# The input projection of a decoder layer: a plain first group, eight chunk buffers, and loads issued earlier

## The chip, the cores and the metric

The kernel runs on one core of a Trainium2 chip. The metric is the device time of one execution in microseconds (us). Engines: PE is TensorE's matmul side, PEld its weight loads, DVE is VectorE, ACT is ScalarE, POOL is GpSimd, SP is SyncE, which here issues the DMAs. Operands of the large products are split into a high and a low part (fp32r), so each step of a product is three matmuls.

## What is computed

One decoder layer in float32, with 2048 tokens of width 1024. The part that matters is its first step:

```python
mod = jax.nn.silu(c) @ w_ada[layer] + b_ada[layer]
sh_m, sc_m, gt_m, sh_f, sc_f, gt_f = jnp.split(mod, 6, axis=-1)
h = _rmsnorm(x, g_pre_mix[layer]) * (1.0 + sc_m[:, None]) + sh_m[:, None]
proj = h @ w_in        # inside _token_mixer; w_in is 1024 x 4864
```

Attention and pooling, a merge, an output projection and a mixture of experts follow. The change does not touch them.

## The kernel before

`project` (line 81) computes the modulation, the normalised and modulated tokens, and `proj`, transposed: 38 tiles of 128 output channels by 2048 tokens. The tiles are taken in 19 pairs, and the tokens in two halves of 1024. Pair by half gives 38 groups, g = 0 to 37: the first 19 are the first half. A group is a 256 x 1024 result, made as a 2 by 2 block product by a Winograd form with seven block products instead of eight (`NP` = 7). Each block product is 4 steps of contraction by three matmuls (high by high, high by low, low by high: lines 599, 601, 602), so 12 matmuls of 128x512, and a group has 84. The seven right-hand blocks come from the tokens: R11, R21, R22 and the four combinations T1 to T4, with R12 only inside them. Their high halves are written by ACT (`right_high`, line 443) and their low halves by DVE (`right_low`, line 718), one time per half of the tokens. The left blocks come from the weights: DVE makes four sums per group (`left_sums`, line 726), ACT the high halves (`left_high`, line 451), GpSimd the low halves (`left_low`, line 561). Results are taken out of PSUM by ACT (`take_t`, `take_c11`) and DVE (`take_u2` to `take_c12`). Each engine runs its own list in program order and waits on semaphores; so does SP.

The start. SP loads `w_ada` for the first modulation in eight chunks of 1 MB into three buffers (`ada`, `RING` = 3), so that chunk k waits for chunk k-3 to be added (line 324); tokens 0 to 3 (tiles of 128 tokens) go behind chunk 3 (`X_FIRST`), tokens 4 to 7 behind the first weights. DVE adds each chunk, scaled, to an accumulator (`add_chunk`, line 694), and scales the token tiles by the reciprocal root (lines 687, 692); ACT makes square and root (`mean_square`, line 425). TensorE sums the accumulator over the partitions with 32 one-column matmuls (line 643), `modulation` gives shift and scale (708), TensorE transposes the tokens in 16 steps of four (`turn`, line 610), and the evictions apply shift and scale (435, 715). The first eight steps are the first 512 tokens, R11 and R21, the others R12 and R22. Group 0 does product 0 and product 2 between the turns and the others when T1 to T4 are there.

The middle. In groups 1 to 4 the tokens of the second half are turned as well (`hp_turn`, line 622, and `turned_even`, `turned_odd`) and stored to `half_vars`. In groups 6 to 8 their T1 to T4 are made in four pieces (`make_t`, line 810): SP loads a piece into `w_rest`, DVE makes it, SP stores it and loads the next. In groups 9 to 16 the other 4096 columns of `w_ada` are added, one chunk of 2 MB a group, on DVE (line 889). Ahead of group 17 (`ROW_GROUP`) 32 one-column matmuls sum them (line 669); DVE finishes the modulation in group 17 and copies its rows in group 18 (line 905). `stage_high` and `stage_low` bring the seven right-hand blocks of the second half in during group 18 and into 19, from `load_stage` (line 291). In groups 20 to 33 two tiles of later weights a group are cut into halves (`cut_later`, ACT, line 486; `cut_low`, GpSimd, line 567; stored by SP, line 296), loaded by `load_later` (line 286) in the group that cuts them. In groups 22 to 29 DVE also makes the window means of the pooling branch (`window_mean`, line 781).

## Time and profile before

| | us |
|---|---|
| three runs of the kernel | 2446.75, 2448.61, 2457.27 |
| median | 2448.61 |
| the profiled execution | 2444.88 |
| its span in the profile | 2443.2 |
| PE busy | 2250.8 (92%) |
| DVE, ACT, POOL busy | 1503.8, 1186.1, 775.6 |
| mean granted clock of TensorE, share of full | 0.967 |

A granted clock of 1.00 is 2.4 GHz, 0.5 is 1.2 GHz. The projection stage ends at about 870 us. In a row of the timeline come the start in us, the duration, engine, line, operation and tiles, and in brackets the idle time of that engine just before it and who ended it. Idle time matters where the engine is TensorE, or where TensorE later waits for that engine.

### The profile page before, as it was taken

How to read it: one execution, taken by the hardware profiler on the slowest of the kernel's cores; microseconds unless marked ns; L12 is line 12 of the kernel's file. 1: busy time of each engine (PE TensorE's matmuls, PEld its weight loads, DVE VectorE, ACT ScalarE, POOL GpSimd, SP SyncE). 2: the span in 40 equal slices, each digit the busy share in tenths (PEclk: the TensorE clock that was granted, in tenths of full speed). 3: DMA queues.
4: the chain of work that ended last, by engine and by line, in shares of the span. 5: the costliest groups of instructions: out<-in, count | busy, mean ns of one | idle time of the engine just before them, and what ended most of it. 6: DMA issues, size and time to landing. Idle time of an engine off the chain costs nothing. (4 is left out here: it accounts for less than half of the span.)

```text
span 2443.2 us, 40525 instructions
## 1 busy us (share of the span) xinstructions
PE 2250.8 (92%) x13011; PEld 1927.1 (79%) x13012; DVE 1503.8 (62%) x1987; ACT 1186.1 (49%) x1977; POOL 775.6 (32%) x602
## 2 busy tenths in 40 slices
PE   2799999999999989989989976989999999999995
PEld 2687888787778878867778865988999999999992
DVE  7655765445673368857724457886866385646645
ACT  3442322433333246754432215886866485756745
POOL 1444565465566431000045522211212121122120
PEclk8899999899999999999999987999999999999998
DMA  6256666558776254458865437999998497878987
GB/s 241 93 184 206 223 206 224 191 184 271 241 262 240 108 195 168 140 192 283 255 204 164 139 117 240 354 354 292 354 312 285 121 352 242 271 238 255 289 268 292
DMA packets 360910, 565.04 MB, mean 231 GB/s; under 512 B 49680, under 2 KB 265344, under 8 KB 356352
## 3 DMA queue, kind: packets, MB, share of 16 engines
q1 hardware_dynamic: 338224, 481.77, 57.8%
q0 software_dynamic: 18000, 65.54, 10.4%
q10 hardware_dynamic: 4608, 16.78, 1.7%
q8 instruction: 38, 0.62, 0.1%
q14 instruction: 40, 0.33, 0.0%
HBM read 421.18 MB, written 142.82 MB: 231 GB/s over the span
## 5 line engine op out<-in xcount | busy, mean ns | idle before, releaser
L599 PE MATMUL proj_psum<-proj_v,proj_l_hi 128*128 128x512 f32 x1064 | 427.5, 402 | 46.1 <-DVE proj_v L720 20.7
L2241 PE MATMUL moe_p_gu<-moe_hi_gu,moe_xT_hi 128*128 128x256 f32 x1504 | 427.0, 284 | 1.5 <-DVE moe_xT_lo L2403 1.5
L2242 PE MATMUL moe_p_gu<-moe_lo_gu,moe_xT_hi 128*128 128x256 f32 x1504 | 422.7, 281 | 0.0
L602 PE MATMUL proj_psum<-proj_v,proj_l_lo 128*128 128x512 f32 x1064 | 422.7, 397 | 0.0
L2243 PE MATMUL moe_p_gu<-moe_hi_gu,moe_xT_lo 128*128 128x256 f32 x1504 | 422.7, 281 | 0.0
L601 PE MATMUL proj_psum<-proj_v,proj_l_hi 128*128 128x512 f32 x1064 | 421.9, 397 | 0.0
L2151 DVE TENSOR_TENSOR moe_lo_gu<-raw_gu,moe_hi_gu 128x1024 fp32r<-128x1024 f32 x256 | 302.9, 1223 | 45.6 <-ACT moe_hi_gu L2145 45.6
L2241 PEld LDWEIGHTS moe_p_gu<-moe_hi_gu,moe_xT_hi 128*128 128x128 f32 x1504 | 284.7, 189 | 3.8 <-issue 1.9
L2242 PEld LDWEIGHTS moe_p_gu<-moe_lo_gu,moe_xT_hi 128*128 128x128 f32 x1504 | 284.9, 189 | 2.1
L2243 PEld LDWEIGHTS moe_p_gu<-moe_hi_gu,moe_xT_lo 128*128 128x128 f32 x1504 | 284.7, 189 | 0.0
L599 PEld LDWEIGHTS proj_psum<-proj_v,proj_l_hi 128*128 128x128 f32 x1064 | 203.4, 191 | 97.8 <-issue 31.9
L564 POOL TENSOR_TENSOR proj_l_lo<-proj_l_sum,proj_l_hi 128x512 fp32r<-128x512 f32 x152 | 237.6, 1564 | 134.1 <-ACT proj_l_hi L423 134.0
L2145 ACT ACTIVATE moe_hi_gu<-raw_gu 128x1024 fp32r<-128x1024 f32 x256 | 255.9, 1052 | 9.0 <-SPq L2163 9.0
L602 PEld LDWEIGHTS proj_psum<-proj_v,proj_l_lo 128*128 128x128 f32 x1064 | 203.0, 191 | 46.1
L601 PEld LDWEIGHTS proj_psum<-proj_v,proj_l_hi 128*128 128x128 f32 x1064 | 203.6, 191 | 44.1
L564 POOL TENSOR_TENSOR proj_l_lo<-proj_raw,proj_l_hi 128x512 fp32r<-128x512 f32 x114 | 168.0, 1473 | 211.2 <-ACT proj_l_hi L423 211.2
L2201 POOL DMA_INDIRECT y_sum<-moe_ys,moe_place x47 | 93.3, 1985 | 269.2 <-ACT moe_ys L2358 269.2
L2241 PE MATMUL moe_p_y<-moe_hi_d,moe_hT_hi 128*128 128x512 f32 x376 | 160.7, 427 | 0.0
L2194 POOL COPY moe_row<-slot_rows 128x1 int32 (+1 forms) x49 | 24.1, 492 | 407.9 <-PE moe_p_turn L2233 407.9
L423 ACT ACTIVATE proj_l_hi<-proj_l_sum 128x512 fp32r<-128x512 f32 x152 | 95.2, 627 | 118.2 <-PE proj_psum L602 110.6
L423 ACT ACTIVATE proj_l_hi<-proj_raw 128x512 fp32r<-128x512 f32 x114 | 71.8, 630 | 165.0 <-PE proj_psum L602 165.0
L2151 DVE TENSOR_TENSOR moe_lo_d<-raw_d,moe_hi_d 128x1024 fp32r<-128x1024 f32 x128 | 148.2, 1211 | 2.7 <-ACT moe_hi_d L2145 2.7
(347 smaller groups left out, 4292.0 us busy)
## 6 DMA issues: line engine op xcount, KB each, us to landing
raw_gu<-in_w_exp_gate SPq DMA_DIRECT2D x256, 256.0 KB, 6.1
raw_gu<-in_w_exp_up SPq DMA_DIRECT2D x256, 256.0 KB, 7.2
raw_d<-in_w_exp_down SPq DMA_DIRECT2D x128, 512.0 KB, 10.2
proj_raw<-in_w_in SPq DMA_DIRECT2D x38, 1024.0 KB, 7.4
projected<-proj_out SPq DMA_DIRECT2D x76, 512.0 KB, 3.6
proj_w_rest<-in_w_ada SPq DMA_DIRECT2D x8, 2048.0 KB, 10.1
y_sum<-proj_w_rest SPq DMA_DIRECT2D x20, 512.0 KB, 3.6
proj_ada<-in_w_ada SPq DMA_DIRECT2D x8, 1024.0 KB, 6.3
```

Source lines behind the costliest of these rows:

```text
L423: copy = lambda dst, src: nc.scalar.activation(dst, src, ACT.Copy)
L564: pool.tensor_tensor(l_lo[:, SLOT[i], :, :], left_block(g, i), l_hi[:, SLOT[i], :, :], ALU.subtract).then_inc(l_ready, 1)
L599: pe.matmul(bank, l_hi[:, slot, k, :], v_hi(i)[:, k, :], start=(k == 0 and not again), stop=False, skip_group_check=again)
L601: pe.matmul(bank, l_hi[:, slot, k, :], v_lo(i)[:, k, :], start=False, stop=False, skip_group_check=again)
L602: mm = pe.matmul(bank, l_lo[:, slot, k, :], v_hi(i)[:, k, :], start=False, stop=(k == HK - 1), skip_group_check=again)
L2145: nc.scalar.activation(hi_part(g), raw_part(g), ACT.Copy).then_inc(hi_ready[g], 1)
L2151: dve.tensor_tensor(lo_part(g), raw_part(g), hi_part(g), ALU.subtract).then_inc(lo_ready[g], 1)
L2194: pool.tensor_copy(row[:, :], slot_rows[:, ds(b, 1)]).then_inc(row_ready, 1)
L2201: pool.indirect_dma_start(out=y_sum, out_offset=bass.IndirectOffsetOnAxis(ap=rows[:, 0:1], axis=0), in_=ys[:, :], in_offset=None, compute_ ...
L2241: pe.matmul(bank, x_hi, w_hi, start=first, stop=False)
L2242: pe.matmul(bank, x_hi, w_lo, start=False, stop=False)
L2243: return pe.matmul(bank, x_lo, w_hi, start=False, stop=last)
```

## The change

Tokens 0 to 3 are loaded behind chunk 2, tokens 4 to 7 behind chunk 5, and each of the eight chunks has a buffer of its own, so no chunk waits. ACT takes over the scaling of all eight token tiles. Group 0 is done as eight plain block products (`multiply_plain`), 96 matmuls, with R11, R21, R12 and R22 alone; group 1 is then the first in Winograd form. ACT takes results and high halves in a new order, DVE makes the high half of R21, and T1 to T4 are made after both halves of R12 and R22. The turns of the second half's tokens move from groups 1 to 4 to groups 2 to 5. The pieces of T1 to T4 move to groups 7 and 8, are made in place, and have two sets of buffers; each is loaded earlier. The 32 one-column matmuls of the last modulation stand in sixes behind the products of group 17, the transposes of its rows behind product 1 of group 18. Blocks 0 and 1 of the second half are loaded ahead of these sums. `load_later` is issued for the group after.

```diff
-    COLS, RING = 2 * D, 3
+    COLS = 2 * D
...
-    X_FIRST = 3
-    TURNED_FIRST, T_FIRST, ADA_FIRST, ROW_GROUP, CUT_FIRST, ZERO_FIRST, POOL_FIRST, QK_GROUP = 1, 6, 9, 17, 20, 21, 22, 32
+    X_FIRST, X_NEXT = 2, 5
+    TURNED_FIRST, T_FIRST, ADA_FIRST, ROW_GROUP, CUT_FIRST, ZERO_FIRST, POOL_FIRST, QK_GROUP = 2, 7, 9, 17, 20, 21, 22, 32
...
-    FIRST_ORDER = (0, 2, 1, 3, 4, 5, 6)
-    TURN_BANK = (1, 2, 3, 4, 5, 6, 0, 7, 1, 2, 3, 4, 5, 6, 7, 1)
-    FREED_BY = {8: 0, 9: 1, 10: 2, 11: 3, 12: 4, 13: 5, 14: 7, 15: 8}
+    PLAIN = ((0, R11, 0, True, False), (1, R11, 2, True, False), (2, R21, 0, False, True), (3, R21, 2, False, True),
+             (0, R12, 4, True, False), (1, R12, 3, True, False), (2, R22, 4, False, True), (3, R22, 3, False, True))
+    SLOT_FREE, C11_AT, C21_AT, C12_AT, C22_AT = (4, 5, 6, 7), 2, 3, 6, 7
+    TURN_BANK = (1, 2, 3, 4, 5, 6, 0, 7, 1, 5, 6, 7, 3, 4, 1, 5)
+    FREED_BY = {8: 0, 9: 4, 10: 5, 11: 7, 12: 2, 13: 3, 14: 8, 15: 9}
+    BY_ACT = (1, 3, 9, 11, 13, 15)
...
-        return ((0,), (1,)) if g == T_FIRST else ((2,), ()) if g == T_FIRST + 1 else ((3,), ()) if g == T_FIRST + 2 else ((), ())
+        return ((0,), (1,)) if g == T_FIRST else ((2, 3), ()) if g == T_FIRST + 1 else ((), ())
...
+        chunk = [ada[:, 0, :], ada[:, 1, :], ada[:, 2, :], w_rest[:, 0:2 * D], w_rest[:, ds(2 * D, 2 * D)], first_qk[:, 0, :],
+                 first_qk[:, 1, :], out[:, 0, :]]
...
-            return by_rows(first_qk[:, i % 4, :]) if i % 4 < 2 else by_rows(w_rest[:, ds((i % 4 - 2) * 2 * D, 2 * D)])
+            return by_rows(first_qk[:, i % 4 - 2, :]) if i % 4 >= 2 else by_rows(w_rest[:, ds(i % 4 * 2 * D, 2 * D)])
...
+                    if kk >= 2:
+                        sp.wait_ge(t_stored, 64 * (kk - 1))
                     for b, v in enumerate(PIECES):
-                        sp.dma_start(piece_in(b), half_vars[v, kk]).then_inc(t_loaded, 16)
+                        sp.dma_start(piece(kk, b), half_vars[v, kk]).then_inc(t_loaded[kk % 2], 16)
...
-                    if k >= RING:
-                        sp.wait_ge(chunk_used, k - RING + 1)
-                    sp.dma_start(ada[:, k % RING, :], ada_in[:, k, 0:COLS]).then_inc(chunk_loaded[k % RING], 16)
-                    if k == X_FIRST:
+                    sp.dma_start(chunk[k], ada_in[:, k, 0:COLS]).then_inc(chunk_loaded[k], 16)
+                    if k in (X_FIRST, X_NEXT):
                         for t in range(4):
-                            load_x(t)
+                            load_x(t if k == X_FIRST else 4 + t)
...
                 load_raw(0)
-                for t in range(4, KD):
-                    load_x(t)
...
-                        load_pieces(kk + 1)
+                        load_pieces(kk + 2)
...
                         load_pieces(0)
+                        load_pieces(1)
                     for kk in t_pieces(g)[0]:
                         store_made(kk)
-                        if kk < 3:
-                            load_pieces(kk + 1)
+                        if kk == 0:
+                            load_pieces(2)
...
                     if g == ROW_GROUP:
+                        sp.wait_ge(rest_used, KD + 1)
+                        load_stage(0)
+                        load_stage(1)
                         sp.wait_ge(rest_summed, 1)
-                        for i in range(4):
-                            load_stage(i)
+                        load_stage(2)
+                        load_stage(3)
                     if g == ROW_GROUP + 1:
                         sp.wait_ge(final_ready, 1)
...
                     if g == PAIRS - 1:
                         for i in range(4, NP):
                             load_stage(i)
-                    for n in later_of(g):
+                    if g == CUT_FIRST - 1:
+                        sp.wait_ge(r_ready[T4], 2)
+                    for n in later_of(g + 1):
                         load_later(n)
...
-                for t in range(4):
-                    mean_square(t)
+                for first in (0, 4):
+                    for t in range(first, first + 4):
+                        mean_square(t)
+                    for t in range(first, first + 4):
+                        scale_x(t)
                 evict(1)
                 evict(3)
-                act.wait_ge(by_dve, 2)
-                act.wait_ge(by_act, 2)
+                all_evicted(act, range(4))
                 right_high(R11, early_block[R11])
-                evict(5)
-                evict(7)
-                for i in range(4):
-                    left_high(0, i)
-                act.wait_ge(by_dve, 4)
-                act.wait_ge(by_act, 4)
-                right_high(R21, early_block[R21])
-                for t in range(4, KD):
-                    mean_square(t)
-                take_t(0)
+                plain_left_high(0)
+                plain_left_high(1)
+                for n in range(2, 4):
+                    plain_left_high(n)
+                act.wait_ge(l_hi_ready, 4)
+                act.sem_inc(l_hi_ready, NP - 4)
                 for step in (9, 11, 13, 15):
                     evict(step)
-                left_high(0, 4)
-                act.wait_ge(by_dve, 8)
-                act.wait_ge(by_act, 8)
+                all_evicted(act, range(12))
+                right_high(R12, early_block[R12])
+                all_evicted(act, range(16))
+                right_high(R22, early_block[R22])
+                plain_take(C11_AT, 0, 0, 0, c11_taken)
+                plain_take(C21_AT, 2, 1, 0, c21_taken)
                 act.wait_ge(blocks_ready, 3)
                 right_high(T2, early_block[T2])
-                take_c11(0)
+                left_high(1, 0)
+                left_high(1, 1)
                 right_high(T3, early_block[T3])
+                left_high(1, 2)
+                plain_take(C12_AT, 4, 0, 1, w_taken)
+                left_high(1, 3)
+                plain_take(C22_AT, 3, 1, 1, z_taken)
+                act.wait_ge(c11_taken, 1)
+                act.wait_ge(c21_taken, 1)
+                act.wait_ge(w_taken, 1)
+                act.wait_ge(z_taken, 1)
+                act.sem_inc(tile_ready, 1)
+                act.sem_inc(t_taken, 1)
+                right_high(T1, early_block[T1])
                 act.wait_ge(blocks_ready, 4)
+                take_t(1)
+                left_high(1, 4)
                 right_high(T4, early_block[T4])
-                right_high(T1, early_block[T1])
-                right_high(R22, early_block[R22])
-                for g in range(GROUPS):
...
+                def multiply_plain(n):
+                    slot, right, bank, first, last = PLAIN[n]
+                    pe.wait_ge(l_ready, slot + 1)
+                    pe.wait_ge(r_ready[right], 1)
+                    for k in range(HK):
+                        pe.matmul(psum[:, bank, :], l_hi[:, slot, k, :], v_hi(right)[:, k, :], start=(k == 0 and first), stop=False)
+                        pe.matmul(psum[:, bank, :], l_hi[:, slot, k, :], v_lo(right)[:, k, :], start=False, stop=False)
+                        mm = pe.matmul(psum[:, bank, :], l_lo[:, slot, k, :], v_hi(right)[:, k, :], start=False,
+                                       stop=(k == HK - 1 and last))
+                    if n != 1:
+                        mm.then_inc(multiplied, 1)
...
+                all_evicted(pe, (2, 6))
+                for step in range(8, 14):
                     turn(step)
-                multiply(0, 2, True)
-                for step in range(12, 16):
+                multiply_plain(0)
+                for step in range(14, 16):
                     turn(step)
-                for i in FIRST_ORDER[2:]:
-                    multiply(0, i, True)
+                multiply_plain(1)
+                multiply_plain(2)
+                multiply_plain(3)
+                all_evicted(pe, (13,))
+                multiply_plain(4)
+                all_evicted(pe, (12,))
+                for n in range(5, 8):
+                    multiply_plain(n)
+                group(1, 1)
                 for g in range(TURNED_FIRST, TURNED_FIRST + 4):
                     for i in range(NP):
-                        multiply(g, i, False)
+                        multiply(g, i)
                         if 2 <= i < 6:
                             hp_turn(g - TURNED_FIRST, i - 2)
                 with pe.Fori(TURNED_FIRST + 4, ROW_GROUP - 1) as g:
...
                 group(ROW_GROUP - 1)
-                pe.wait_ge(rest_used, KD + 1)
-                for n in range(4 * KD):
-                    mm = pe.matmul(rest_sums[:, n:n + 1], acc[:, ds(n * P, P)], ones[:, :], start=True, stop=True)
-                mm.then_inc(rest_summed, 1)
-                group(ROW_GROUP)
-                pe.wait_ge(mod_ready, 4)
-                pe.transpose(final_rows, mod_final[:, :], ident[:, :]).then_inc(final_turned, 1)
-                with pe.Fori(ROW_GROUP + 1, PAIRS) as g:
-                    group(g)
-                group(PAIRS, True)
+                per = -(-4 * KD // (NP - 1))
+                for i in range(NP):
+                    multiply(ROW_GROUP, i)
+                    if i == 0:
+                        pe.wait_ge(rest_used, KD + 1)
+                    for n in range(per * i, min(per * (i + 1), 4 * KD)):
+                        mm = pe.matmul(rest_sums[:, n:n + 1], acc[:, ds(n * P, P)], ones[:, :], start=True, stop=True)
+                        if n == 4 * KD - 1:
+                            mm.then_inc(rest_summed, 1)
+                assert PAIRS == ROW_GROUP + 2
+                for i in range(NP):
+                    multiply(ROW_GROUP + 1, i)
+                    if i == 1:
+                        pe.wait_ge(mod_ready, 4)
+                        pe.transpose(final_rows, mod_final[:, :], ident[:, :]).then_inc(final_turned, 1)
+                group(PAIRS, 2)
...
+                    a, b, c_, d = (piece(kk, n) for n in range(4))
+                    dve.wait_ge(t_loaded[kk % 2], 64 * (kk // 2 + 1))
+                    chain.link(tt(a, c_, a, ALU.subtract))
+                    tt(c_, d, c_, ALU.subtract)
+                    chain.link(tt(d, d, a, ALU.subtract))
+                    chain.link(tt(b, b, d, ALU.subtract))
...
                 for t in range(4):
                     reciprocal(t)
-                    scale_x(t)
-                for k in range(KD - 2, KD):
-                    add_chunk(k)
+                add_chunk(KD - 2)
+                for t in range(4, KD):
+                    reciprocal(t)
+                add_chunk(KD - 1)
                 dve.wait_ge(mod_taken, 1)
                 modulation(0)
                 evict(0)
                 evict(2)
                 modulation(1)
-                evict(4)
-                evict(6)
-                left_sums(0)
+                for step in range(4, 8):
+                    evict(step)
                 right_low(R11, early_block[R11], 0)
+                dve.wait_ge(by_dve, evicted_by(7))
+                dve.tensor_copy(v_hi(R21), early_block[R21]).then_inc(v_hi_ready[R21], 1)
                 right_low(R21, early_block[R21], 0)
-                for t in range(4, KD):
-                    reciprocal(t)
-                    scale_x(t)
                 for step in (8, 10, 12, 14):
                     evict(step)
-                dve.wait_ge(by_dve, 8)
-                dve.wait_ge(by_act, 8)
-                dve.wait_ge(r_ready[R11], 1)
+                right_low(R12, early_block[R12], 0)
+                right_low(R22, early_block[R22], 0)
                 tt(early_block[T3], early_block[R22], early_block[R12], ALU.subtract).then_inc(blocks_ready, 1)
                 tt(early_block[T1], early_block[R12], early_block[R11], ALU.subtract).then_inc(blocks_ready, 1)
                 dve.wait_ge(blocks_ready, 2)
                 tt(early_block[T2], early_block[R22], early_block[T1], ALU.subtract).then_inc(blocks_ready, 1)
-                dve.wait_ge(blocks_ready, 3)
-                dve.wait_ge(r_ready[R21], 1)
-                tt(early_block[T4], early_block[R21], early_block[T2], ALU.subtract).then_inc(blocks_ready, 1)
+                dve.sem_inc(s_ready, 4)
+                left_sums(1)
                 right_low(T2, early_block[T2], 0)
                 right_low(T3, early_block[T3], 0)
-                take_u2(0)
+                tt(early_block[T4], early_block[R21], early_block[T2], ALU.subtract).then_inc(blocks_ready, 1)
+                dve.sem_inc(u2_taken, 1)
+                dve.sem_inc(u3_taken, 1)
+                take_u2(1)
                 right_low(T4, early_block[T4], 0)
                 right_low(T1, early_block[T1], 0)
-                right_low(R22, early_block[R22], 0)
-                for g in range(GROUPS):
-                    if g and g != PAIRS:
+                for g in range(1, GROUPS):
```

## Rows read from the trace of the kernel before

**Rows 1.** Windows: stretch, us, busy time (count) of each engine, clock, DMA share, GB/s

```profile
240.00:280.00 40.00, 40.00 (x176) 32.81 (x176) 28.48 (x32) 12.05 (x19) 19.88 (x15) 1.00 0.74 248
...
51.00:101.00 50.00, 32.30 (x128) 25.72 (x129) 40.39 (x33) 22.41 (x30) 19.36 (x8) 0.75 0.13 42
...
200.00:245.00 45.00, 41.50 (x175) 33.62 (x175) 25.82 (x31) 12.21 (x19) 20.84 (x15) 0.96 0.54 187
...
411.00:455.00 44.00, 43.07 (x193) 36.77 (x192) 17.24 (x25) 7.08 (x12) 15.10 (x10) 0.84 0.51 187
...
557.00:735.00 178.00, 163.81 (x689) 130.81 (x689) 113.76 (x123) 56.17 (x91) 108.40 (x75) 0.97 0.80 263
```

**Rows 2.** Timeline of TensorE, two matmuls in a row at half clock

```profile
53.18 0.63 PE L601 MATMUL proj_psum<-proj_v,proj_l_hi 128*128 128x512 f32 x1
...
53.61 0.63 PE L602 MATMUL proj_psum<-proj_v,proj_l_lo 128*128 128x512 f32 x1
```

**Rows 3.** Timeline of the first 42 us, up to the first scale

```profile
20.84 1.04 ACT L429 ACTIVATE proj_cut<-proj_x_early 128x1024 f32<-128x1024 f32 x1
...
22.21 1.04 ACT L429 ACTIVATE proj_cut<-proj_x_early 128x1024 f32<-128x1024 f32 x1
...
24.41 4.82 DVE L698 SCALAR_TENSOR_TENSOR proj_ada<-proj_ada,proj_act_c 128x2048 f32<-128x2048 f32 x2 [5.23 <-DMA proj_ada<-in_w_ada]
...
32.69 4.80 DVE L698 SCALAR_TENSOR_TENSOR proj_ada<-proj_ada,proj_act_c 128x2048 f32<-128x2048 f32 x2
...
38.00 3.71 PE L643 MATMUL proj_psum<-proj_ones,proj_ada 128*128 128x1 f32 x32
...
40.29 0.16 DVE L708 SCALAR_TENSOR_TENSOR proj_scale<-proj_scale,proj_cols 128x4 f32<-128x4 f32 x1
```

**Rows 4.** Timeline of TensorE, first matmuls of products 1 and 6 of group 0

```profile
80.37 0.76 PE L599 MATMUL proj_psum<-proj_v,proj_l_hi 128*128 128x512 f32 x1 [13.53 <-DVE proj_v L720]
...
95.52 0.47 PE L599 MATMUL proj_psum<-proj_v,proj_l_hi 128*128 128x512 f32 x1 [0.30 <-DVE proj_v L720]
```

**Rows 5.** Windows: the DMA queue in the chunks' time

```profile
14.00:27.00 13.00, 0.00 (x0) 0.00 (x0) 7.38 (x5) 6.73 (x13) 0.00 (x0) 1.00 1.02 420
```

**Rows 6.** Timeline of DVE, operations alone and beside GpSimd

```profile
29.44 0.75 DVE L692 TENSOR_SCALAR proj_x_early<-proj_x_early,proj_rstd 128x1024 f32<-128x1024 f32 x1
...
51.12 3.36 DVE L720 TENSOR_TENSOR proj_v<-proj_out,proj_v 128x2048 fp32r<-128x2048 f32 x1
...
54.59 1.59 DVE L692 TENSOR_SCALAR proj_x_early<-proj_x_early,proj_rstd 128x1024 f32<-128x1024 f32 x1
...
73.41 2.29 DVE L862 TENSOR_TENSOR first_qk<-first_qk,proj_w_rest 128x2048 f32<-128x2048 f32 x1
```

**Rows 7.** Timeline of group 7, DVE and TensorE

```profile
228.87 0.69 DVE L816 TENSOR_TENSOR proj_w_rest<-proj_w_rest 128x512 f32<-128x512 f32 x1 [3.05 <-DMA proj_w_rest<-half_vars]
...
233.01 0.76 PE L599 MATMUL proj_psum<-proj_v,proj_l_hi 128*128 128x512 f32 x1 [3.50 <-DVE proj_out L743]
```

**Rows 8.** Timeline of TensorE, the sums ahead of group 17

```profile
421.28 11.49 PE L669 MATMUL proj_psum<-proj_ones,first_qk 128*128 128x1 f32 x64 [0.93 <-DVE first_qk L889]
```

**Rows 9.** Timeline of groups 18 and 19, DVE and TensorE

```profile
470.95 0.27 DVE L905 COPY proj_rows<-proj_psum 32x128 f32<-32x128 f32 x1
...
485.42 0.77 PE L599 MATMUL proj_psum<-proj_v,proj_l_hi 128*128 128x512 f32 x1 [5.56 <-ACT proj_out L423]
```

**Rows 10.** TensorE from 557 us on: group of line 599, and two of its waits

```profile
L599 PE MATMUL proj_psum<-proj_v,proj_l_hi 128*128 128x512 f32 x230 | 92.9, 404 | 14.2 <-POOL proj_l_lo L564 11.3 <-DVE proj_out L743 2.8
...
601.71 0.80 PE L599 MATMUL proj_psum<-proj_v,proj_l_hi 128*128 128x512 f32 x1 [2.91 <-POOL proj_l_lo L564]
...
721.77 0.47 PE L599 MATMUL proj_psum<-proj_v,proj_l_hi 128*128 128x512 f32 x1 [1.89 <-DVE proj_out L743]
```

**Rows 11.** ACT in group 26, and DMA issues from 556 us on (count, KB, median landing)

```profile
644.71 0.63 ACT L490 ACTIVATE proj_cut<-proj_w_rest 128x512 fp32r<-128x512 f32 x1 [11.84 <-DMA proj_w_rest<-in_w_out]
...
proj_w_rest<-in_w_out SPq DMA_DIRECT2D x10, 256.0 KB, 7.2
```

More of the change, by code:

```diff
@@ L141, in project @@
             x_early = early.enter_context(nc.sbuf_tensor("proj_x_early", [P, KD, D], F32))
-            ada = early.enter_context(nc.sbuf_tensor("proj_ada", [P, RING + 1, COLS], F32))
+            ada = early.enter_context(nc.sbuf_tensor("proj_ada", [P, 4, COLS], F32))
         v_late = [s.sb(f"v{i}", [P, 2, HK, BLK], F32R) for i in range(4)]
         v_soon = [s.sb(f"v{i}", [P, 2, HK, BLK], F32R) for i in range(4, NP)]
-        v_of = dict(zip((T2, T4, T3, T1, R11, R21, R22), v_late + v_soon))
+        v_of = dict(zip((T2, T4, T3, T1, R11, R21, R22, R12), v_late + v_soon + v_late[3:]))
         v_hi = lambda i: v_of[i][:, 0, :, :]
@@ L204, in turn_of, with evicted_by, all_evicted @@
             return c, k, early_block[block][:, k % HK, :]
+        def evicted_by(step):
+            return sum((n in BY_ACT) == (step in BY_ACT) for n in range(step + 1))
+        def all_evicted(eng, steps):
+            for on, sem in ((True, by_act), (False, by_dve)):
+                last = [n for n in steps if (n in BY_ACT) == on]
+                if last:
+                    eng.wait_ge(sem, evicted_by(last[-1]))
         def x_half(t):
@@ L216, in hp_bank @@
             return psum[:, SPARE + step % 3, :].rearrange("p (k c) -> p k c", c=2 * P)
-        piece_in = lambda b: w_rest[:, ds(b * BLK, BLK)]
-        piece_out = lambda b: w_rest[:, ds(2 * D + b * BLK, BLK)]
-        PIECES, MADE = (R11, R21, R12, R22), (T1, T2, T3, T4)
+        piece = lambda kk, b: w_rest[:, ds(kk % 2 * 2 * D + b * BLK, BLK)]
+        PIECES, MADE = (R11, R21, R12, R22), (T1, T4, T3, T2)
         def left(g, u, kh):
@@ L477, in turned_odd @@
                         if step == 1:
[L478 removed]
+                            act.wait_ge(r_ready[R22 if q % 2 else T4], 1)
                             if q >= 2:
@@ L594, in multiply @@
                         pe.wait_ge(u2_taken, g + 1)
-                    elif not (isinstance(g, int) and g == 0):
+                    else:
                         pe.wait_ge({0: c11_taken, 1: u3_taken, 4: c21_taken, 5: z_taken, 6: w_taken}[i], g)
```

102 lines of the change are left out of this document (53 added, 49 removed).

## The prediction

> **What bounds the kernel now.** The diff touches one stage, the projection (until about 870 us), where TensorE is the engine that is nearly always busy. So time is won only where it waits, runs at its lower clock, or does work that can go. I read the windows first. A steady stretch, 240 to 280 us, does 176 matmuls in 40 us, 0.227 us each [rows 1]: a group of 84 takes 19.1 us. Against this stand 51 to 101 us (128 in 50 us) and 557 to 735 us (689 in 178) [rows 1]. The timeline then shows where each wait lies and who ended it, and the same instructions at half clock follow each other after 0.43 us [rows 2]. I number groups from 0. The sum has five terms.
>
> **A, the start.** Before: DVE adds chunks 4 and 5 until 29.2, scales four x tiles, adds chunks 6 and 7 from 32.7 to 37.5; TensorE sums the columns from 38.0, and the first scale is there at 40.45 (T0) [rows 3]. Product 1 of group 0 starts at 80.37 after a hole of 13.5 us: it needs T2, and so all sixteen turned tiles. The last product starts at 95.52 [rows 4], so group 1 starts at 98.3, 57.8 us after T0.
>
> After, T0: chunk 4 (7.3 MB into the queue before and after) is first used at 24.4; the 5.2 MB behind it at the steady 420 GB/s [rows 5] take 12.5 us, so the last chunk is usable at 36.9. That is not the last thing. DVE adds chunk 5 until about 29.3 and only then gives the reciprocals; ACT scales x tiles 0 to 3 (about 0.95 each, as its square of the same size takes 1.04) until 33.5, and only then takes squares and roots of tiles 4 to 7, 1.37 each by the starts of two squares, until 39.0 [rows 3]. DVE, in order, waits for them ahead of the add of chunk 7 (2.4): it ends at 41.6 instead of 37.5. So T0 is 44.2, a loss of 3.7. Ends: 2 and 5.
>
> The Trainium skill, "DMA: Bandwidth & Descriptors", "Where 436 GB/s comes from", has the memory side bind transfers at about 358 GB/s; this trace shows 420 [rows 5], and the measurement decides. By the page's figure the last chunk would come an estimated 2 us later, at the same time as the roots, and the result would stay.
>
> After, from T0, in us behind it: DVE evicts six tiles until 4.8 and makes the low half of R11 in 3.36, beside GpSimd [rows 6], until 8.2. TensorE turns tiles 6 to 13 until 9.4, does plain product 0 at half clock until about 14, then turns 14 and 15, which wait for an eviction that stands behind DVE's copy and low half of R21. The copy (128x2048) lies between 1.4 (by 0.75 for a one-input operation of half the size) and 3.2 (twice its 1.59 beside GpSimd) [rows 6]; I take 1.8, since GpSimd works beside it for a part. So R21 is done at 13.2, eviction 8 at 14, turn 15 at 15.4. From there plain products 1 to 7 need 7 x 2.75. ACT's and DVE's halves make R12 ready at 20.4 and R22 at 22.6, both ahead of their use (23.6 and 29). Group 0 ends at 34.6; its 12 matmuls more, 2.75 us, are in that. Then group 1 is the late one. On DVE follow three block differences (2.29 each [rows 6]), four left sums (2.5), the low halves of T2 and T3, the T4 block, u2, the low halves of T4 and T1, each 2.3 alone and 3.36 beside GpSimd, whose left lows stretch likewise. So GpSimd's left lows for products 0, 1 and 2 come at 35.2, 38.4 and 41.7, and T1 at 48; the products follow with gaps of 0.5 to 1 us, and group 1 ends at 56.3, at 100.5 us. Before it ended at 98.3 + 19.2 + 1.9 for its transposes = 119.4. These transposes move to group 5: the gain is 119.4 - 100.5 - 1.9 = 17.0. I take 16, for clock left at half a little longer. Ends: 9 (T0 5 late, half clock until the third product, 3.36 for each of DVE's steps) and 21 (no gap, T0 2 late).
>
> The rule of the Trainium skill, "GPSIMD Engine Reference", "Specifications", that GpSimd contends with DVE instructions that have two SBUF inputs or a two-port mode, speaks against moving the copy of R21 to DVE; the trace agrees, 2.29 alone against 3.36 us [rows 6].
>
> **B, the T blocks.** In group 7 DVE waits 3.05 us for pieces that are loaded only after the last are stored, u2 comes behind that, and TensorE idles 3.50 us [rows 7]; 200 to 245 us has a clock of 0.96, 1.8 us lost [rows 1]. After, two pieces are loaded a group ahead, so the second is at hand when group 7 ends. Pieces 2 and 3 are made together in the middle of group 8, under 5.5 us, which puts the result of product 4 some 3 us late; its next user, product 4 of the next group, is 16 us on. SP's waits for stores hold up the raw load behind them by a few us, of a group's cover. Gain 5.0; ends 2 and 5.3.
>
> **C, the sums of the last modulation.** 32 one-column matmuls (64 records) start after 0.93 us of idle and take 11.49 [rows 8]: 12.4. From 411 to 455 us the clock is 0.84, 14 us at half [rows 1]; less than 9 of these are in the sums, so group 17 pays about 2.4. At full clock half as many took 3.71 us [rows 3], so all take 7.4, in sixes behind products. Six last 1.4 us; an idle of 1.89 us left the clock up (the next matmul took 0.47), one of 2.91 did not (0.80) [rows 10]. So I take full clock: 14.8 - 7.4, less 0.1 for switching, is 7.3; ends 1 (all at half clock) and 8. The wait for the last addition gets a product of 2.75 us as cover, against 0.93.
>
> **D, the second half's blocks.** TensorE idles 5.56 us at 485.4, for an eviction that stands behind ACT's work on the last three blocks; SP loads these once DVE has copied the modulation rows at 470.95 [rows 9]. The diff loads the first two blocks earlier, but not these. Gain 0; ends 0 and 3.
>
> **E, the later weights.** 557 to 735 us: 14.2 us idle of TensorE, 11.3 for GpSimd and 2.8 for DVE [rows 10], and a clock of 0.97, 5.3 us lost [rows 1]: 19.5. In group 26 ACT waits 11.84 us for the weights with the next group's left blocks queued behind it; such loads take a median of 7.2 us [rows 11]. After, they are issued a group (19 us) ahead: the wait goes, and GpSimd's cut falls where it idles now. Late next is DVE, whose window means hold u2 behind the last product of groups 28 and 29, the 2.8 above. Part of it goes too, as the cut no longer runs beside them. The next wait of ACT is for the store of the last cut, issued some 4 us after it could be. I keep 2.5 back: gain 17; ends 8 and 19.5.
>
> The sum: 16 + 5 + 7.3 + 0 + 17 = 45.3. Against the profiled execution's 2444.9 this gives 2399.6. The median of the runs stands 3.7 above that execution, the lowest 1.9 above; I say 2402.
>
> **The rivals.** (1) The start gives little: T0 5 late, and DVE's pace of 3.36 sets group 1. For it: DVE is busy for 40.4 of the 50 us from 51 [rows 1], and all of that work stays; against: most of GpSimd's work lies elsewhere. A is 5: 2413. (2) E is held by DVE and by transfers: their share of 557 to 735 is 0.80 [rows 1] and becomes 0.88 with shorter groups, so landings grow towards 20 us. E is 7: 2412. (3) Slower: transfers become the bound of groups 22 to 33. A group moves 5.6 MB (263 GB/s over 21.3 us), 17 us of transfers at that share. It decides once they need over 19.4 us a group, and the kernel ends slower than before from 23.3 (46.6 us over twelve groups); at 24.5 it is 5.1 x 12 = 61: 2463. Against: nothing is added to what is moved. (4) The change doesn't do what it says: the one-column sums between products keep the clock at half in group 17, and the plain group stays at half clock: C and A at their lower ends, 2402 + 6 + 7 = 2415. (5) All upper ends: 2390.
>
> **How the numbers follow.** Forecast 0.58, (1) 0.13, (2) 0.12, (3) 0.03, (4) 0.05, (5) 0.05, several of these together with no more than 12 us gained 0.04. The range 2387 to 2421 holds the forecast with 8 either way, and (1), (2), (4), (5). A measurement tells about 0.5%, 12 us, from no change. Faster by over 0.5% (under 2436): 0.93; within: 0.04; slower: 0.03.
>
> **What would show it.** T0 near 44, with ACT's four squares ending just ahead of the last chunk's add; plain product 0 near T0 + 9; group 2 starting near 100; no idle over 1 us in groups 7 and 8; sums at 0.11 us a record; 5 to 6 us of idle before product 2 of group 19 as now; ACT without waits for weights, and under 3 us of idle in groups 23 to 30. Wrong would be: T0 past 46, a hole over 3 us in group 1, half clock in group 17, or ACT waiting for stores of cuts with TensorE behind it.

## The result, and the profile after

The changed kernel takes a median of 2428.81 us (2421.82 to 2433.23, 5 runs) against 2449.44 for the kernel before (2446.75 to 2457.27, 5 runs): a ratio of 0.9902, 95% interval 0.9877 to 0.9927. It is faster by about 21 us. The forecast was 2402, range 2387 to 2421, and was wrong: the time lies outside the range, and of the 45 us forecast less than half came.

The profiled execution took 2433.09 us, with a span of 2431.4. I cut the projection's stage at the starts of the first matmuls of its groups, in both profiles:

| us | before | after | forecast gain | measured gain |
|---|---|---|---|---|
| start of group 2; the gain less 1.9 for the transposes now in group 5 (A) | 119.4 | 102.6 | 16 | 14.9 |
| groups 6 to 9 (B) | 82.1 | 86.4 | 5 | -4.3 |
| groups 10 to 18 (C) | 189.6 | 182.3 | 7.3 | 7.3 |
| group 19 (D) | 27.2 | 28.0 | 0 | -0.8 |
| groups 20 to 30 (E) | 232.1 | 230.8 | 17 | 1.3 |
| end of the stage | 870.2 | 851.9 | 45.3 | 18.3 |

So three terms stand and two miss: E lacks 15.7 us and B 9.3, of 27.0 in all. The windows of the profile after (stretch, us, busy time and count of PE, PEld, DVE, ACT and POOL, clock, DMA share, GB/s), at the places of [rows 1]:

```profile
51.00:103.00 52.00, 48.49 (x214) 39.50 (x215) 46.23 (x32) 22.66 (x26) 28.34 (x12) 0.95 0.23 81
240.00:272.00 32.00, 27.01 (x109) 21.73 (x109) 23.80 (x23) 7.33 (x11) 12.47 (x9) 0.89 0.75 272
409.00:455.00 46.00, 46.00 (x236) 38.86 (x235) 25.80 (x30) 17.69 (x22) 24.82 (x15) 1.00 0.56 184
540.00:732.00 192.00, 179.35 (x755) 144.56 (x754) 132.04 (x131) 61.31 (x99) 120.88 (x81) 0.97 0.77 257
```

The start is dense now (214 matmuls in 52 us), group 17 runs without a gap at full clock, and the last line has hardly moved: 12.65 us idle of 192 and a clock of 0.97, where [rows 1] had 14.2 of 178 and 0.97. The second line is a new hole. The waits of TensorE up to 860 us (us in total, times, longest) say who ends the idle time:

```profile
...
PE proj_psum L663 <- DVE proj_out L819: 19.1, 6, 5.0
...
PE proj_psum L663 <- ACT proj_out L445: 5.7, 2, 5.4
...
PE proj_psum L707 <- DVE proj_ada L774: 2.6, 1, 2.6
PE proj_psum L735 <- DMA proj_rows<-in_g_post_ffn: 1.4, 1, 1.4
PE proj_psum L663 <- POOL proj_l_lo L612: 0.8, 3, 0.3
```

GpSimd, which ended 11.3 us in [rows 10], is down to 0.8; DVE at L819 stands in its place, with 12.3 us of its 19.1 between 540 and 740 us. L819 is u2, DVE's addition of product 2, and product 3 of the next group needs its bank back. This is term E as forecast up to "late next is DVE", and then not: DVE was late at once, by as much as GpSimd had been. Groups 29 and 30, on DVE, ACT and TensorE:

```profile
681.99 1.08 DVE L823 TENSOR_TENSOR proj_out<-proj_psum,proj_out 128x512 f32<-128x512 f32 x1 [4.76 <-PE proj_psum L666]
...
685.64 3.54 DVE L874 TENSOR_TENSOR first_qk<-first_qk 128x1039 f32<-128x1039 f32 x2
...
691.35 0.62 ACT L526 ACTIVATE proj_cut<-proj_w_rest 128x512 fp32r<-128x512 f32 x1
...
692.56 1.19 DVE L838 TENSOR_TENSOR proj_out<-proj_psum,proj_out 128x512 f32<-128x512 f32 x1
693.93 4.24 DVE L874 TENSOR_TENSOR first_qk<-first_qk 128x1033 f32<-128x1033 f32 x2 [0.19 <-DVE proj_out L838]
698.21 1.13 DVE L880 TENSOR_TENSOR first_qk<-first_qk,proj_inv 128x15 f32<-128x15 f32 x1
699.37 0.17 DVE L881 TENSOR_TENSOR first_qk<-first_qk 128x15 f32<-128x15 f32 x1
699.46 1.20 DVE L882 SCALAR_TENSOR_TENSOR first_qk<-first_qk 128x1009 f32<-128x1009 f32 x1
700.89 0.69 DVE L819 TENSOR_TENSOR proj_out<-proj_psum,proj_out 128x512 f32<-128x512 f32 x1 [0.23 <-DVE first_qk L882]
...
701.73 0.77 PE L663 MATMUL proj_psum<-proj_v,proj_l_hi 128*128 128x512 f32 x1 [3.29 <-DVE proj_out L819]
```

ACT makes the cut at 691.35 without having waited for its weights. But between DVE's last result of group 29 (L838) and u2 stand 7 us of window means: two sums, the head, the final. Product 3 starts after 3.29 us of idle, at half clock (0.77). At 681.99 the same DVE sat idle for 4.76 us, waiting for product 3: it has room in each group and spends it at the wrong place.

The hole of B, in groups 8 and 9:

```profile
241.78 0.68 DVE L889 TENSOR_TENSOR proj_w_rest<-proj_w_rest 128x512 f32<-128x512 f32 x1
...
246.78 0.69 DVE L889 TENSOR_TENSOR proj_w_rest<-proj_w_rest 128x512 f32<-128x512 f32 x1 [1.28 <-DMA proj_w_rest<-half_vars]
...
249.93 1.67 DVE L892 TENSOR_TENSOR proj_w_rest<-proj_w_rest 128x512 f32<-128x512 f32 x1
...
253.81 0.69 DVE L838 TENSOR_TENSOR proj_out<-proj_psum,proj_out 128x512 f32<-128x512 f32 x1
255.57 3.47 DVE L995 MEMSET first_qk<- 128x4096 f32 x1 [1.07 <-issue]
258.96 0.96 DVE L819 TENSOR_TENSOR proj_out<-proj_psum,proj_out 128x512 f32<-128x512 f32 x1
...
260.07 0.77 PE L663 MATMUL proj_psum<-proj_v,proj_l_hi 128*128 128x512 f32 x1 [4.99 <-DVE proj_out L819]
```

Pieces 2 and 3 of the T blocks hold DVE from 241.8 to 251.6, 9.8 us (the forecast had under 5.5); the results come late behind them, then the memset of the accumulator takes 3.47 us more, and u2 comes last. TensorE idles 4.99 us before product 3 of group 9. Piece 1 makes a smaller hole in group 8: it holds DVE from 230.47 to 234.53 us, behind the results of group 7 and ahead of u2, and TensorE idles 1.82 us at 235.59. Groups 6 to 9 last 19.2, 19.2, 21.3 and 26.6 us, where before they lasted 19.2, 24.4, 19.2 and 19.2.

The start, as in [rows 3]:

```profile
39.31 0.16 DVE L763 RECIPROCAL proj_rstd<-proj_root 128x1 f32<-128x1 f32 x1 [1.20 <-ACT proj_root L453]
39.39 2.35 DVE L774 SCALAR_TENSOR_TENSOR proj_ada<-proj_out,proj_act_c,proj_ada 128x2048 f32<-128x2048 f32 x1
41.89 6.12 PE L707 MATMUL proj_psum<-proj_ones,proj_ada 128*128 128x1 f32 x32 [2.64 <-DVE proj_ada L774]
44.96 0.16 DVE L784 SCALAR_TENSOR_TENSOR proj_scale<-proj_scale,proj_cols 128x4 f32<-128x4 f32 x1
```

The last root ends just ahead of the last chunk's add, and T0 is 45.12 (forecast 44.2). Plain product 0 starts at 54.64, T0 + 9.5.

### The profile page after: what moved, and what is told of

The parts are those of the page before. It is cut to its first block and busy times, and to the rows that moved or that the text cites. A ratio compares the mean times of both kernels' runs of the same rounds, so it can differ in the third digit from the quotient of the medians.

```text
span 2431.4 us, 40513 instructions
## 1 busy us (share of the span) xinstructions
PE 2258.7 (93%) x13023; PEld 1934.6 (80%) x13024; DVE 1508.2 (62%) x1973; ACT 1191.9 (49%) x1982; POOL 773.9 (32%) x599
## 5 line engine op out<-in xcount | busy, mean ns | idle before, releaser
L663 PE MATMUL proj_psum<-proj_v,proj_l_hi 128*128 128x512 f32 x1036 | 415.8, 401 | 25.7 <-DVE proj_out L819 19.1
L665 PE MATMUL proj_psum<-proj_v,proj_l_hi 128*128 128x512 f32 x1036 | 410.4, 396 | 0.0
L666 PE MATMUL proj_psum<-proj_v,proj_l_lo 128*128 128x512 f32 x1036 | 409.5, 395 | 0.0
L612 POOL TENSOR_TENSOR proj_l_lo<-proj_l_sum,proj_l_hi 128x512 fp32r<-128x512 f32 x148 | 231.3, 1564 | 126.0 <-ACT proj_l_hi L445 126.0
L663 PEld LDWEIGHTS proj_psum<-proj_v,proj_l_hi 128*128 128x128 f32 x1036 | 197.3, 190 | 74.0 <-issue 23.7
L666 PEld LDWEIGHTS proj_psum<-proj_v,proj_l_lo 128*128 128x128 f32 x1036 | 197.1, 190 | 45.8
L665 PEld LDWEIGHTS proj_psum<-proj_v,proj_l_hi 128*128 128x128 f32 x1036 | 197.5, 191 | 41.7
```

Of the source, the lines that this page charges most:

```text
L612: pool.tensor_tensor(l_lo[:, SLOT[i], :, :], left_block(g, i), l_hi[:, SLOT[i], :, :], ALU.subtract).then_inc(l_ready, 1)
L663: pe.matmul(bank, l_hi[:, slot, k, :], v_hi(i)[:, k, :], start=(k == 0 and not again), stop=False, skip_group_check=again)
L665: pe.matmul(bank, l_hi[:, slot, k, :], v_lo(i)[:, k, :], start=False, stop=False, skip_group_check=again)
L666: mm = pe.matmul(bank, l_lo[:, slot, k, :], v_hi(i)[:, k, :], start=False, stop=(k == HK - 1), skip_group_check=again)
```

## The experiments

My theory for E: TensorE has two paths of nearly the same length in groups 23 to 30, weights through ACT and GpSimd, and window means through DVE ahead of u2; taking one away gives little. The rival: the early weights bring nothing in themselves, because transfers or stores hold them. For B: the memset and the two pieces together hold u2. Each edit is to the changed kernel unless the kernel before is named, and the length of a stage is between the first matmuls of its groups, from one profiled execution each. Where the code of a stretch is the same in several of them, its length still differs: groups 20 to 30 take 229.4 to 230.8 us (the changed kernel, e4, e5, e8, e11), groups 6 to 9 take 86.4 to 88.0 where nothing there was edited, and group 2 starts at 101.4 to 103.8. Groups 31 to 37, in which TensorE hardly waits, take 137.4 us in the changed kernel and 134.7 to 135.1 in all its variants but e12, so an end of the stage that comes up to 2.7 us earlier says nothing.

**Both paths of E, apart and together.** e1 loads the later weights in their own group again; e7 is the kernel before with the loads a group ahead and nothing else.

```diff
# e1, SP
-                    if g == CUT_FIRST - 1:
+                    if g == CUT_FIRST:
...
-                    for n in later_of(g + 1):
+                    for n in later_of(g):
# e7, SP, in the kernel before
-                    for n in later_of(g):
+                    if g == CUT_FIRST - 1:
+                        sp.wait_ge(r_ready[R22], 2)
+                    for n in later_of(g + 1):
```

> The changed kernel with the later weights loaded again in the group that cuts them; all else as changed. By the forecast (the wait for the weights is what groups 20 to 30 lose) these groups take 17 us more than the 230.8 us of the changed kernel, and the whole 17 more. By the new theory (DVE, with u2 behind the window means, is a second path of nearly the same length) they take 229 to 236 us and the whole moves by no more than 5 us.

> The kernel before with one part alone: later weights loaded a group ahead. By the forecast 17 us less than before. New theory: groups 20 to 30 take 228 to 233 us against 232.1, the whole moves by 0 to 4 us.

e2 (the kernel before) and e3 (the changed kernel) cut the window means down to one short memset and one pass, in both alike; the result of the pooling is left out:

```diff
-                    for step in range(steps_of):
...
-                        chain.link(tt(dst[:, at:wide], src[:, at:wide], src[:, at - reach:wide - reach], ALU.add))
+                    if not later:
...
+                        chain.link(dve.memset(scan[result_of(n)][:, 16:16 + window], 0.0))
...
+                        chain.link(dve.tensor_scalar(made, raw_u, 1.0 / window, None, ALU.mult))
```

> The kernel before, with each window mean cut down to one multiplication and a small memset (the pooling result is left out); loads, stores and semaphores stay. New theory: DVE leaves the path, the wait for weights stays on it: groups 20 to 30 fall from 232.1 us to 225 to 230. Forecast's view (only weights matter): the same, minus the 2.8 us of TensorE idle that DVE ended.

> The changed kernel with the same cut-down window means. New theory: with DVE free the earlier loads now pay: groups 20 to 30 take about 213 us (11 at 19.2 to 19.6), 17 us less than the changed kernel, and 12 to 17 less than the kernel before with the same cut. If transfers were the second path instead, these groups stay above 225 us.

Groups 20 to 30, in us:

| | weights in their own group | a group ahead |
|---|---|---|
| window means as they are | before 232.1, e1 232.5 | after 230.8, e7 233.2 |
| window means cut down | e2 220.1 | e3 211.5 |

The early loads alone give nothing (232.1 to 233.2, 232.5 to 230.8), the short windows alone 12.0, both 20.6: eleven groups of 19.2. With DVE out of the way the same early loads are worth 8.6. e2 came out under the 225 to 230 expected, and so e3 gained 8.6 on it instead of 12 to 17. So my theory was half right. Above the 211.5 us of e3, late weights alone keep 8.6 us (e2), window means alone 19.3 (the changed kernel) to 21.7 (e7), both 20.6: the two paths overlap, but DVE's is the longer. It also lengthened the other: between 540 and 740 us GpSimd ended 11.3 us of TensorE's idle time in the kernel before and 5.9 in e2. The waits of TensorE from 540 to 740 us, of e1 first, then of e7:

```profile
PE proj_psum L663 <- POOL proj_l_lo L612: 12.5, 5, 5.7
PE proj_psum L663 <- DVE proj_out L819: 1.8, 1, 1.8
```

```profile
PE proj_psum L601 <- DVE proj_out L745: 13.5, 5, 3.3
PE proj_psum L601 <- ACT proj_out L425: 0.6, 1, 0.6
```

The idle time keeps its size and changes its owner, as it does where the second path is at least as long.

The early loads themselves lengthened that second path. The sums of the window means between 540 and 740 us (count, busy us in all, mean ns of one), in the kernel before and in e7, which differ in the loads alone:

```profile
L798 DVE TENSOR_TENSOR first_qk<-first_qk 128x1039 f32<-128x1039 f32 (+3 forms) x20 | 29.0, 1452 | 4.3 <-DMA first_qk<-projected 3.1 <-DVE proj_out L762 0.7
```

```profile
L800 DVE TENSOR_TENSOR first_qk<-first_qk 128x1039 f32<-128x1039 f32 (+3 forms) x20 | 37.1, 1853 | 5.1 <-DMA first_qk<-projected 4.0 <-DVE proj_out L764 0.7
```

The same 20 sums take 8.1 us longer. In the kernel before 13 of the 36 operations of the window means meet no operation of GpSimd, in e7 and in the changed kernel one. GpSimd, no longer held up by late weights, works beside them. How much of TensorE's wait this makes, no run takes apart.

The whole kernels: e1 0.9924 of before (0.9905 to 0.9944, median 2430.35), e7 0.9978 (0.9958 to 0.9999, 2446.24). e2 and e3 had 1.0025 (1.0006 to 1.0043) and 0.9922 (0.9903 to 0.9942), which says nothing of this, since the stages behind them work on other data: only the projection is read.

**Order, not load.** e6 removes no work: DVE finishes the window mean of a group behind u2 of the next.

```diff
+                    if pool_unit(g - 1):
+                        window_mean(g - 1, True)
...
-                    if pool_unit(g):
-                        window_mean(g, True)
```

> The changed kernel with the second part of each window mean moved behind u2 of the next group, into the 3 to 5 us in which DVE waits for product 3. If DVE's order is what makes u2 late, the idle before product 3 of groups 27, 29 and 30 goes and groups 20 to 30 take 216 to 224 us instead of 230.8. If DVE's load as such (about 20 us a group) or the store and load behind the window mean set the pace, they stay above 227.

Groups 20 to 30 take 215.0 us, 15.8 less, and the kernel 0.9871 of before (0.9847 to 0.9896, median 2416.39). That interval overlaps the changed kernel's (0.9877 to 0.9927), so the stage shows the gain and the whole does not by itself. The window of e6 in which the changed kernel lost 12.65 us:

```profile
540.00:732.00 192.00, 192.00 (x829) 155.77 (x829) 138.69 (x138) 67.27 (x109) 127.43 (x90) 1.00 0.84 278
```

TensorE has no gap and a clock of 1.00, while DVE is busier than in the changed kernel (138.69 against 132.04). The transfers carry 278 GB/s at a share of 0.84, so they did not bind, as rival 2 had it in part and rival 3 whole.

e12 joins e6's order with e1's loads, to see what the early loads are worth once DVE is out of the way.

> The changed kernel with the second part of the window means behind u2, but the later weights loaded in the group that cuts them. New theory: with DVE off the path the wait for the weights shows again: groups 20 to 30 take 222 to 228 us against 215.0 with the early loads and 232.5 without either. If the early loads count for nothing even then, they take 215.

248.9 us, far over what I expected, and the whole at 0.999 of before (0.9969 to 1.001, median 2450.52). In SP's order in group 27, counted from the group's first matmul, e1 issues the store of a window mean at 8.0 us, the next load of window data at 8.8 and the weights at 10.7; e12 issues them at 12.3, 12.7 and 14.0. In groups 27 to 30 the weights come 3.3 to 5.2 us later. The wait of ACT and the waits of TensorE from 540 to 740 us in e12:

```profile
630.36 0.63 ACT L526 ACTIVATE proj_cut<-proj_w_rest 128x512 fp32r<-128x512 f32 x1 [12.62 <-DMA proj_w_rest<-in_w_out]
```

```profile
PE proj_psum L663 <- POOL proj_l_lo L612: 25.3, 8, 6.3
```

The mean that DVE finishes later is stored later, and SP keeps the weights queued behind that store. So with the better order on DVE the early loads are worth 248.9 - 215.0 = 33.9 us; with the old one, 1.7, hardly more than two executions differ by. Of the 33.9, 16.4 (248.9 against e1's 232.5) is harm that the new order does only where the weights are queued behind that store. The change's fifth part was a good one that nothing could show alone.

**B, the memset and the pieces.** e4 moves the memset to group 6, e5 drops it (the first addition to the accumulator writes it).

```diff
# e4, DVE
-                    if g == ADA_FIRST - 1:
+                    if g == T_FIRST - 1:
+                        dve.wait_ge(h_stored, 32 * 4)
# e5, DVE
...
+                        else:
+                            dve.tensor_scalar(acc, w_rest[:, :], act_c[:, 0:1], None, ALU.mult).then_inc(rest_used, 1)
...
-                        dve.memset(acc, 0.0).then_inc(rest_used, 1)
+                        dve.sem_inc(rest_used, 1)
```

> The changed kernel with DVE's 3.5 us clearing of the modulation accumulator moved from the end of group 8 to the end of group 6, where DVE idles 4.4 us. If the clearing, behind two pieces made in group 8, is what makes u2 of group 9 late, group 9 falls from 26.6 us to 20 to 22 and the stage ends 4 to 6 us earlier. If the two pieces alone suffice to make it late, group 9 stays above 24.

> The changed kernel without that clearing: the first chunk is multiplied into the accumulator (one input) instead of added to zeros. Group 9 as in the run with the moved clearing or 1 us better (20 to 22 us), since also the first addition, 5.6 us, becomes 2.7 to 5; the stage ends 4 to 7 us earlier.

Groups 6 to 9 take 81.3 us in e4 and 83.6 in e5, against 86.4. Group 9 takes 20.0 in e4, as expected, and 23.8 in e5, where 20 to 22 was. But e4's groups 10 to 16 take 141.1 instead of 136.5, and 4.6 of its 5.1 us are gone. DVE's waits for the 2 MB chunks between 255 and 345 us, of the changed kernel and of e4:

```profile
DVE first_qk L961 <- DMA proj_w_rest<-in_w_ada: 8.9, 3, 4.5
```

```profile
DVE first_qk L961 <- DMA proj_w_rest<-in_w_ada: 15.1, 4, 5.6
```

DVE reaches the additions earlier, the chunks are not there yet, and in order it holds u2 until they are. In e4's groups 10 to 16 u2 ends 2.0 us of TensorE's idle time and GpSimd 2.8, so the chunks are shown for u2's part; the other is open. The whole: e4 0.9906 (0.9884 to 0.9928, median 2428.12), e5 0.9907 (0.9876 to 0.9938, 2424.41), neither distinguishable from the changed kernel. What the other part of group 9's loss in e5 is, the pieces by their length or by their place, I did not try apart.

**A, the roots ahead of the last chunk.** e8 adds the last chunk before the reciprocals of tiles 4 to 7, for which DVE waits.

```diff
+                add_chunk(KD - 1)
                 for t in range(4, KD):
                     reciprocal(t)
-                add_chunk(KD - 1)
```

> The changed kernel with the reciprocals of tokens 4 to 7 behind the add of the last chunk instead of ahead of it. The last chunk is then added as soon as it lands, about 37 us instead of 39.4: the first scale comes 1.5 to 2.5 us earlier than 45.1, and the stage ends 1 to 2.5 us earlier. If landing is what sets it, nothing moves.

```profile
37.13 2.35 DVE L774 SCALAR_TENSOR_TENSOR proj_ada<-proj_out,proj_act_c,proj_ada 128x2048 f32<-128x2048 f32 x1 [0.23 <-DMA proj_out<-in_w_ada]
39.63 3.99 PE L707 MATMUL proj_psum<-proj_ones,proj_ada 128*128 128x1 f32 x32 [0.44 <-DVE proj_ada L774]
49.51 1.22 DVE L924 CAST proj_v<-proj_out 128x2048 fp32r<-128x2048 f32 x1
```

The chunk lands at 37.1, where the forecast had 36.9, and T0 is 42.08 instead of 45.12. That is 3.0 us, more than the 2.26 by which the add moved and than the 1.5 to 2.5 expected. In both profiles TensorE's granted clock is 1.00 from 39 to 42 us, 0.64 or 0.65 from 42 to 45 and 0.50 from 45 to 48; e8's sums are nearly done when it falls, and the same 32 take 3.99 us instead of 6.12. Group 2 starts at 96.3 instead of 102.6, and the stage ends 9.4 us earlier, where 1 to 2.5 was expected. Not all of it is the edit's: in e9 and e10, which have it too, group 2 starts at 98.8. The whole: 0.9898 (0.9872 to 0.9925, median 2423.1), not to be told from the changed kernel.

**C, the sums in one block.** e11 puts all of them behind product 0 of group 17.

```diff
-                per = -(-4 * KD // (NP - 1))
+                per = 4 * KD
```

> The changed kernel with all 32 one-column sums in one piece behind product 0 of group 17. By the forecast of step C the clock falls in a piece as it did before: groups 17 and 18 take 50 to 53 us instead of 45.8. If the interleaving gave nothing, they stay within 1 us.

```profile
413.25 8.76 PE L743 MATMUL proj_psum<-proj_ones,first_qk 128*128 128x1 f32 x64
...
409.00:455.00 46.00, 46.00 (x222) 39.07 (x221) 22.86 (x27) 17.07 (x21) 23.34 (x14) 0.93 0.52 184
```

Groups 17 and 18 take 48.9 us instead of 45.8, and the clock of the window is 0.93 where the changed kernel has 1.00, with TensorE busy throughout in both. So spreading is worth 3.1 us of the 7.3, less than the 4 to 7 expected. The other 4.2 us I did not take apart: before, 0.93 us of idle preceded them, they took 11.49 us against 8.76 here, and the window's clock was 0.84. The kernel, at 0.9897 (0.9857 to 0.9938, median 2430.6), does not tell.

**Together.** e9 joins e5, e6 and e8. e10 also moves the chunks' additions behind u2 of the next group, and the sums behind products 3 to 6.

> The changed kernel with three of the edits tried singly: reciprocals of tokens 4 to 7 behind the last chunk (its stage ended 9.4 us earlier), the accumulator not cleared (4.9), the second part of the window means behind u2 of the next group (17.1, of which 15.8 in groups 20 to 30). They lie in different places, so they should add: the stage ends 25 to 32 us before the changed kernel's 851.9 us, and the whole falls to 2396 to 2405 us. If what is gained early is taken back by waits for transfers later, less than 20 us.

> As the combined version, and the addition of each 2 MB modulation chunk moves behind u2 of the next group too; the one-column sums move to products 3 to 6 of group 17. If DVE's order is what costs in groups 9 to 16, groups 6 to 16 take 2 to 6 us less than in the combined version. If the chunks' landing is what is waited for, the later addition holds up the next load and these groups stay or take up to 5 us more.

e9: 0.9822 of before (0.9778 to 0.9866, median 2412.96), the stage ends at 826.3, 25.6 us ahead of the changed kernel, where 25 to 32 was expected. That is within it only by 2.3 us that lie in groups 31 to 37; groups 20 to 30 gain 13.1 us here, not e6's 15.8, and the start of group 2 gains 3.8, not e8's 6.3. The whole was expected at 2396 to 2405 and missed that, a part of it (1584.6 us against 1579.5) behind the stage. e10: 0.9799 (0.9758 to 0.9841, 2407.38). Both beat the two kernels; against each other they can't be told apart, and in e10's profile groups 6 to 16 take 220.5 us against e9's 217.4: not the 2 to 6 us less that DVE's order would have given, so the moved additions gave nothing there.

## Why the prediction was wrong

**E failed, 17 forecast, 1.3 measured, below the lower end of 8.** The failing step is "Late next is DVE, whose window means hold u2 behind the last product of groups 28 and 29, the 2.8 above. Part of it goes too, as the cut no longer runs beside them." After the change TensorE waits 12.3 us for DVE in that stretch. I took from the waits how long TensorE had stood for DVE while GpSimd was last, and read that as how late DVE was. It is only the excess over the other path. The rows to read were DVE's own: where u2 ended in each group, and what stood before it. In groups 27 to 30 of the kernel before they show window means of 3.5, 5.0, 6.8 and 7.1 us ahead of it. The second half of the step went the other way: GpSimd works beside more of the window means, not fewer, and e7's sums take 37.1 us where they took 29.0. The neighbouring steps held: ACT's 11.84 us wait went, GpSimd's low halves went off the path. ACT does wait for stores of cuts (5.6 us at most), which no matmul paid for. Rival 2 named DVE, though with 7 us kept and with transfers as the other half of the cause; e6 shows the transfers innocent.

**B failed, 5 forecast, -4.3 measured.** The first half was right (group 7 takes 19.2 us instead of 24.4). The failing step is "pieces 2 and 3 are made together in the middle of group 8, under 5.5 us, which puts the result of product 4 some 3 us late; its next user [...] is 16 us on". They take 9.8 us, with a wait for a load of 1.28 and operations stretched beside GpSimd (1.67 us at 249.93, 0.68 at 241.78), and I followed only product 4. Piece 1 ahead of u2 in group 8 costs 1.82 more. Everything behind them on DVE is late too: u2 is the one with the nearest user, and the memset, which was there before and free, stood ahead of it. e4 takes 5.1 us out there, and 4.6 come back later, in part from the chunks' landings.

**A stood, 16 forecast, 14.9 measured.** The last add ended at 41.74, as forecast (41.6). T0 came at 45.12 for 44.2: the forecast put it 2.6 us behind the add, though before it was 2.95 (37.5 to 40.45), and it was 3.38, as TensorE's clock fell under the sums. Group 1 began at T0 + 37.1 for T0 + 34.6, and lasted 20.5 us for 21.7; so the small miss is the sum of errors both ways. Rival 1 (A is 5) was wrong. The copy of R21 took 2.30 us where I took 1.8, between ends of 1.4 and 3.2 from [rows 6].

The Trainium skill, "VectorE: DVE Perf Modes", "The perf-mode tier table", gives 1.227 us for an fp32 copy of 2048 elements; e8 shows 1.22 for this one, and the changed kernel 2.30.

**C stood, 7.3 forecast, 7.3 measured**, with sums in sixes at 1.39 us (forecast 1.4) and full clock. A wait of 1.4 us for a small load ahead of group 16, which the profile of before does not have, is in it; the profiles of e4, e5 and e11 do not have it either. Rival 4 was wrong. **D stood** within 0.8: TensorE still waits 5.38 us for ACT before product 2 of group 19, as 5.56 in [rows 9].

**The rest of the kernel.** Behind the stage come 1573.0 us in the profile of before and 1573.2 in e7's, but 1575.7 to 1584.6 in those of the changed kernel and its variants that leave the data alone. These are single executions. By the medians the change gained 20.6 us, more than the 18.3 of the stage; by the profiled executions 11.8. I didn't try what decides this, and it stays open.

## What to carry to other kernels

Before taking a wait away, work out for every engine that feeds the waiting one when it would be ready without that wait: the gain is the distance to the second latest, and the waits of the bound engine show only the latest. Then ask what the engine that is set free will work beside: here it made the second path longer. On an engine that works in order, ask of each operation who needs it next, and put the ones with an early user first; e6 gained 15.8 us in the stage by order alone. A part that measures nothing may still be needed: the early loads are worth 1.7 us in one order and 33.9 in the other, and 8.6 with DVE out of the way.

## What the runs showed of the hardware

A tiny operation of DVE with two inputs in SBUF waits for the end of GpSimd's operation that is under way. In group 30 of the changed kernel, L880 above works on 15 columns and takes 1.13 us at 698.21, and L881, as small, takes 0.17 at 699.37. GpSimd meanwhile:

```profile
697.05 2.25 POOL L612 TENSOR_TENSOR proj_l_lo<-proj_l_sum,proj_l_hi 128x512 fp32r<-128x512 f32 x1
699.66 2.12 POOL L612 TENSOR_TENSOR proj_l_lo<-proj_l_sum,proj_l_hi 128x512 fp32r<-128x512 f32 x1 [0.36 <-ACT proj_l_hi L445]
```

The 0.17 falls into its gap; GpSimd's own operation takes 2.1 to 2.25 there and 1.3 elsewhere. The price is about 1 us an operation, at 15 columns (1.13 against 0.17) as at 512 (1.67 against 0.68 to 0.69, in the rows of the hole of B) and at 2048 (3.36 against 2.29 in [rows 6]), which no estimate by columns gives.

By the Trainium skill, "GPSIMD Engine Reference", "Specifications", the two engines contend for SBUF where a DVE instruction has two SBUF inputs; these rows agree, down to 15 columns.

TensorE's clock fell in a block of one-column matmuls though the engine never idled (0.93 with all in a block, 1.00 with the same ones spread), and 32 of them cost 3.99 us where nearly all ran at full clock (e8) and 6.12 where most ran at half (the changed kernel).
